# Bias rows fetched to three partition groups, and routed rows placed by a turned table of ranks

## The chip, the core and the metric

The kernel runs on one core of a Trainium2 chip. The metric is the device time of one execution in microseconds (us), as the median of several runs. The engines of the core are TensorE (PE, with its weight loads as PEld), VectorE (DVE), ScalarE (ACT), GpSimd (POOL) and SyncE (SP, which here only issues DMAs); 16 DMA engines move data between the chip's memory (HBM) and the on-chip memory (SBUF).

## What is computed

One layer of a decoder trunk for 512 prompt tokens and 32 sample tokens (544 rows of 1024 numbers): a mixer of gated convolution and windowed attention, then a mixture of experts, then a gated projection and a last norm. The change lies in the experts:

```python
logits = x @ w_router + b_router                  # 544 x 32
top_v, top_i = lax.top_k(logits, 4)               # 4 of 32 experts for each token
gate = softmax(top_v)
h = (xb @ w_up[e] + b_up[e]).reshape(rows, 1024, 2)
x_glu = minimum(h[..., 0], 7.0)
x_lin = clip(h[..., 1], -7.0, 7.0)
act = x_glu * sigmoid(1.702 * x_glu) * (x_lin + 1)
y = act @ w_down[e] + b_down[e]                   # summed over the 4 experts, times gate
```

`w_up` of one expert is 1024 x 2048 in float32 (8 MB), `w_down` 1024 x 1024 (4 MB). In all 384 MB of expert weights are read once. 544 tokens to 4 experts each are 2176 routed rows, 68 for an expert on the mean. The router worked out for these inputs gives between 54 and 85 rows to an expert, so that every expert is one block of at most 96 (`CAP`) rows and there are 32 blocks.

## The kernel before

Everything is written out by hand, engine by engine, with semaphores; nothing reorders it.

**Blocks.** One block is one expert with up to 96 rows. TensorE's `body(i)` does the up product of block i (8 chunks of 1 MB of `w_up`, `up_chunk`, L2262) and then the down product of block i-1 (4 chunks of 1 MB of `w_down`, `down_chunk`, L2272). Four column groups of 32 are used: three hold the 96 rows for three quarters of the columns, the fourth holds the last quarter. Before chunk 0 three bias products (L2259) start the three PSUM banks: a stationary `bsel` of 8 x 128 and the moving `bup` of 8 x 512, both on partitions 0 to 7. `bup` holds 4 rows of the high part of the expert's bias and 4 rows of its rest, 2 KB each.

**Weights.** Twelve buffers `raw` of 1 MB each are a ring. SP's `body(i)` first waits until the up product of the block before has used chunk 0 (so that `bup` is free too), issues the two transfers of `bup` (L598, 4 partitions x 2 KB each), and then one chunk at a time as TensorE frees its buffer (L610). Before the first block the same is done outside the loop: `bup` at L575, chunks 6 and 7 at L577, the down chunks at L579, chunk 3 at L581. At block 20 (`STASH`) the first three chunks were fetched ahead.

**Rows.** Each token's place in its expert's block is its rank there (how many tokens before it chose the same expert). DVE compares a table `iota` (0 to 127 in each partition) with the ranks (L1511, L1516, L1591); TensorE multiplies the result with token numbers, and partition p gets the number of the token with rank p. GpSimd gathers the rows of a block by these numbers from HBM into `xg` (`rows_from`, L692: an indirect DMA over 96 partitions, 4 KB each), and scatters the block's results `yrow` back to HBM (`rows_to`, L703). A partition without a token gets a number beyond the table and its row is skipped: it moves nothing. With 68 tokens partitions 0 to 67 carry rows and 68 to 95 none.

**After the blocks** come the last down product, the fetch of the gate weights (`w_ple_chunks`, L634 to L638), and the final stage by tiles of 128 tokens.

Of the kernel before, what the change touches and what calls it, by code (L numbers as in the profile page):

```python
# [13 lines left out]
F32 = mybir.dt.float32  # L14
F32R = mybir.dt.float32r
# [3 lines left out]
ACT = mybir.ActivationFunctionType  # L19
AX_X = mybir.AxisListType.X  # L20

P = 128
D = 1024
# [4 lines left out]
T = SEQ + TS  # L28
NT = 5
# [12 lines left out]
NEXP, TOPK = 32, 4  # L42
FF = D
# [13 lines left out]
SETS = 3  # L57
CAP = 32 * SETS
# [30 lines left out]
def build(nc, A, O):  # L89

    with ExitStack() as ctx:
# [114 lines left out]
        which = at("which", [P, NB], F32, R2 + 7168)  # L206
        plain = at("plain", [P, NB], F32, R2 + 7424)
        dstf = at("dstf", [P, NB], F32, R2 + 7680)
        bup = at("bup", [8, 512], F32R, R2 + 5120)
        bsel = at("bsel", [8, SETS, P], F32R, R2 + 35328)  # L210
        bself = at("bself", [8, SETS * P], F32, R1 + 16384)
        hot0 = at("hot0", [P, NT, P], F32, R2 + 7168)
        ent0 = at("ent0", [P, NT], F32, R2 + 9728)
        pad0 = at("pad0", [P, 1], F32, R2 + 9760)
# [254 lines left out]
        def _(sp):  # L469
# [79 lines left out]
            for i in range(NT):  # L549
                if i == 1:  # L550
                    sp.wait_ge(tr_done, NT + 1)
                    sp.dma_start(raw[2][:], w_up[0, 2]).then_inc(landed[2], 16)
                if i == NT - 1:

                    sp.wait_ge(tiles_done, TB)
                    sp.dma_start(iota[:], A["c_iota"]).then_inc(io_in, 16)
                    sp.dma_start(bself[:], A["c_bsel"]).then_inc(io_in, 16)
                    for m in (4, 5):
                        sp.dma_start(raw[m][:], w_up[0, m]).then_inc(landed[m], 16)
                rows = slice(P * i, P * i + ROWS[i])  # L560
# [12 lines left out]
            sp.wait_ge(b_out, 32)  # L573
            for j in range(2):
                sp.dma_start(bup[4 * j:4 * j + 4].bitcast(F32), bs_dram[0, j, 0:2 * FF].rearrange("(q n) -> q n", n=512)).then_inc(bup_in, 16)  # L575
            for m in (6, 7):
                sp.dma_start(raw[m][:], w_up[0, m]).then_inc(landed[m], 16)  # L577
            for c in range(DNC):
# [14 lines left out]
            def body(i, first):  # L593
                e_cur, e_prev = expert_of(i), expert_of(i - 1)

                sp.wait_ge(tiles_done, TB + 1 if first else TB + 12 * i - 15)
                for j in range(2):
                    sp.dma_start(bup[4 * j:4 * j + 4].bitcast(F32),  # L598
                                 bs_dram[bass.ds(e_cur, 1), j, 0:2 * FF].rearrange("e (q n) -> (e q) n", n=512)).then_inc(bup_in, 16)
                for l in range(UPC if first else BLK):  # L600
                    if not first and isinstance(i, int) and i == STASH and l < 3:
                        continue
                    sp.wait_ge(tiles_done, TB + l + 1 if first else TB + 12 * i - 16 + l + 1)
                    if first:
                        src = w_up[1, l]
                    elif l < UPC:
                        src = w_up[bass.ds(e_cur, 1), l].rearrange("e p n -> (e p) n")
                    else:
                        src = w_dn[bass.ds(e_prev, 1), l - UPC].rearrange("e p n -> (e p) n")
                    sp.dma_start(raw[l][:], src).then_inc(landed[l], 16)  # L610
# [141 lines left out]
        def _(act):  # L752
# [265 lines left out]
            act.wait_ge(io_in, 32)  # L1018
            nc.scalar.activation(bsel[:].rearrange("r b m -> r (b m)"), bself[:], ACT.Copy).then_inc(b_rnd, 1)
            pp_copy(2)  # L1020
            pp_copy(3)
            act.wait_ge(tr_done, NT + 2)
# [141 lines left out]
        def _(dve):  # L1164
# [326 lines left out]
            for i in range(NT):  # L1491
# [10 lines left out]
                if i == 1:  # L1502
# [5 lines left out]
            dve.wait_ge(io_in, 32)  # L1508
            dve.wait_ge(rk_mm, 1)
            place = ps[:, 0, 0:NT * NEXP].rearrange("p (i e) -> p i e", e=NEXP)  # L1510
            nc.vector.tensor_tensor(hot0[:], iota[:].unsqueeze(1).broadcast_to([P, NT, P]),  # L1511
                                    place[:, :, 0].unsqueeze(2).broadcast_to([P, NT, P]), ALU.is_equal).then_inc(hot_done, 1)

            nc.vector.tensor_tensor(over[:], ps[:, 0, 200:201].broadcast_to([P, 2]), code[:, 1:3], ALU.is_gt).then_inc(r_step, 1)
            nc.vector.tensor_tensor(ent1[:], mask[:, :, 1], tok1[:].rearrange("p (i k) -> p i k", k=TOPK)[:, :, 0], ALU.mult)
            nc.vector.tensor_tensor(hot1[:], iota[:].unsqueeze(1).broadcast_to([P, NT, P]),  # L1516
                                    place[:, :, 1].unsqueeze(2).broadcast_to([P, NT, P]), ALU.is_equal).then_inc(hot_done, 1)
            dve.wait_ge(r_step, b + 1)
            nc.vector.tensor_tensor(kov[:], over[:], code[:, 3:5], ALU.mult).then_inc(r_step, 1)
# [67 lines left out]
            def slot_hots(tiles):  # L1587

                for i in tiles:
                    mine = slice(TOPK * i, TOPK * i + TOPK)  # L1590
                    nc.vector.tensor_tensor(rank1[:, mine, :], iota[:].unsqueeze(1).broadcast_to([P, TOPK, P]),  # L1591
                                            slot[:, mine].unsqueeze(2).broadcast_to([P, TOPK, P]), ALU.is_equal).then_inc(rank_hot, 1)

            def slot_table():
# [253 lines left out]
        def _(pe):  # L1848
# [407 lines left out]
            def up_chunk(k, xT, w):  # L2256
                if k == 0:
                    for b in range(SETS):
                        mmul(ps[:, b, :], bsel[:, b, :], bup[:], start=True, stop=False)  # L2259
                for b in range(SETS):  # L2260
                    for j, g, q in groups(b):
                        ins = mmul(ps[32 * j:32 * j + 32, b, :], xT[:, k, 32 * g:32 * g + 32], w[:, 512 * q:512 * q + 512],  # L2262
                                   start=False, stop=(k == UPC - 1))
                ins.then_inc(tiles_done, 1)
# [43 lines left out]
            for k in range(UPC):  # L2308
                pe.wait_ge(landed[k], 16 * used[k] + 16)
                if k == 0:  # L2310
                    pe.wait_ge(b_rnd, 2)
                    pe.wait_ge(bup_in, 32)
                    pe.wait_ge(xh_done, 1)
                up_chunk(k, xT, raw[k])
            pe.wait_ge(pp_ev, NT)
# [3 lines left out]
            def body(i, first, late=False):  # L2319
                stash = isinstance(i, int) and i == STASH  # L2320
                for l in range(UPC):
                    if stash and l < 3:
                        pe.wait_ge(ahead_in, 48)
                    else:
                        pe.wait_ge(landed[l], 16 * (used[l] - (lead[l] if late else 0)) + 16 * i + 16)
                    if l == 0:
                        pe.wait_ge(bup_in, 32 * i + 32)
# [188 lines left out]
def constants():  # L2516
# [22 lines left out]
    bsel = np.zeros((8, SETS, P))  # L2539
    for b in range(SETS):  # L2540
        bsel[[b, 4 + b], b, 0:CAP] = 1
        bsel[[SETS, 4 + SETS], b, CAP:] = 1
    out = {
        "c_fold": np.tile(np.eye(TS), (4, 1)),
        "c_ident": np.eye(P), "c_negd": negd, "c_biass": bias, "c_tok": tok, "c_code": code,
        "c_tri": p < np.arange(P)[None, :], "c_ones": np.ones((P, P)),
        "c_pad": TOPK * KROWS + 1 + p, "c_zero": np.zeros((T, D)), "c_bsel": bsel.reshape(8, SETS * P),
        "c_io16": np.broadcast_to(np.arange(MAXOVER), (P, MAXOVER)), "c_io32": np.broadcast_to(np.arange(NEXP), (P, NEXP)),
        "c_iota": np.broadcast_to(np.arange(P), (P, P)),
    }  # L2550
    return {k: np.ascontiguousarray(v.astype(f)) for k, v in out.items()}
```

## Time and profile before

| | us |
|---|---|
| median of 3 runs (lowest, highest) | 1536.05 (1535.56, 1536.28) |
| the profiled execution's own time | 1538.34 |
| its span in the profile | 1536.5 |
| TensorE busy | 1496.2 (97%) |
| VectorE busy | 731.9 (48%) |
| ScalarE busy | 243.2 (16%) |
| GpSimd busy | 103.1 (7%) |
| moved by DMA | 492.04 MB, mean 320 GB/s |

The span is one execution from its first to its last instruction; 1.84 us lie around it. The blocks of the experts take from about 400 to 1442 us. Busy times are shares of the whole span and say little about what sets the end: in the blocks both TensorE and the DMA engines are busy nearly all the time. Which of them sets the pace has to be read from who waits for whom, and from how long a transfer takes from issue to landing.

### The profile page before, as it was taken

Reading aid. Unit: us, or ns where it says so; the run is one execution under the profiler, and the core shown is the slowest. Engines: PE = TensorE matmul, PEld = TensorE weight load, DVE = VectorE, ACT = ScalarE, POOL = GpSimd, SP = SyncE. Lnnn points to the kernel's source line nnn. Section 1 sums busy time; section 2 is a strip of 40 time slices with the busy share of each in tenths; the row PEclk is TensorE's granted clock in tenths of the full one; section 3 lists DMA queues with packets and bytes.
Section 4 is the critical chain, followed back from the end, with each engine's and each line's share of the span. In section 5 each row is a group of like instructions: output and inputs, shape, how many; then the busy total and the mean of one; then the engine's idle time right before and its main releaser. Section 6 shows DMA issues by size and latency. Waiting matters only on the chain.

```text
span 1536.5 us, 38278 instructions
## 1 busy us (share of the span) xinstructions
PE 1496.2 (97%) x16304; PEld 854.4 (56%) x16304; DVE 731.9 (48%) x1619; ACT 243.2 (16%) x443; POOL 103.1 (7%) x136
## 2 busy tenths in 40 slices
PE   8999999999999999999999999999999999999697
PEld 7999999998543334433344333443334433334396
DVE  5457333353545434554345543455434554336584
ACT  5433323232200000000000000000000000001244
POOL 1000000000000000000000000000000000000050
PEclk9999999999999999999999999999999999999899
DMA  7411922352999999999999999999999999999841
GB/s 262 157 56 55 306 93 83 114 212 106 374 407 403 408 407 410 407 398 404 408 410 407 400 402 407 402 388 398 407 411 400 404 396 402 401 404 383 315 159 46
DMA packets 83474, 492.04 MB, mean 320 GB/s; under 512 B 13950, under 2 KB 19174, under 8 KB 30052
## 3 DMA queue, kind: packets, MB, share of 16 engines
q1 hardware_dynamic: 76260, 473.51, 78.4%
q0 software_dynamic: 7056, 17.56, 3.3%
q8 instruction: 49, 0.80, 0.2%
q14 instruction: 13, 0.11, 0.0%
q10 hardware_dynamic: 96, 0.07, 0.0%
HBM read 478.45 MB, written 29.79 MB: 331 GB/s over the span
## 4 chain that ended last, share of the span: by engine, by line
PE 76%; DMA 10%; DVE 5%; SPq 4%; ACT 2%; issue 1%; POOL 0%; DVEq 0%; ACTq 0%
PE ps L2262 36%; PE ps L2272 18%; PE ps L1913 9%; DMA raw<-w_up 6%; PE ps L2103 3%; SPq L610 2%; DMA raw<-w_ple_chunks 2%; PE ps L1853 1%; PE ps L2259 1%; PE ps L1854 1%; PE ps L1855 1%; DVE hq L1731 1%; PE ps L1977 1%; ACT S L836 1%; SPq L598 1%
## 5 line engine op out<-in xcount | busy, mean ns | idle before, releaser
L2262 PE MATMUL ps<-raw,xT 128*32 128x512 f32 x6072 | 660.7, 593 | 2.9 <-DMA raw<-w_up 2.7
L2262 PEld LDWEIGHTS ps<-raw,xT 128*32 128x32 f32 x6072 | 192.2, 110 | 454.4 <-issue 423.7
L2272 PE MATMUL ps<-raw,acT 128*32 128x256 f32 x6144 | 338.1, 379 | 3.1 <-DMA raw<-w_down_rows 3.1
L2272 PEld LDWEIGHTS ps<-raw,acT 128*32 128x32 f32 x6144 | 199.4, 110 | 149.0 <-issue 18.3
L1626 DVE TENSOR_SCALAR gl<-ps 128x256 f32<-128x256 f32 x96 | 34.8, 418 | 451.0 <-ACT gl L1009 451.0
L1659 DVE STREAM_TRANSPOSE acT<-arow 32x192 f32<-32x192 f32 x512 | 189.3, 370 | 7.4
L1650 DVE STREAM_TRANSPOSE xT<-xg 32x256 f32<-32x256 f32 x372 | 161.9, 435 | 13.8 <-DMA xg<-m_rows,ius 8.2
L1009 ACT ACTIVATE gl<-ps 128x256 f32<-128x256 f32 x96 | 29.9, 384 | 662.3 <-PE ps L2262 662.3
L1913 PE MATMUL ps<-aTh,wh 128*128 128x272 f32 x512 | 107.3, 291 | 1.5 <-DVE qTl L1317 1.0
L1913 PE MATMUL ps<-aTh,wl 128*128 128x272 f32 x512 | 106.0, 288 | 0.0
L1913 PE MATMUL ps<-aTl,wh 128*128 128x272 f32 x512 | 105.6, 288 | 0.0
L1168 DVE TENSOR_TENSOR wl<-raw,wh 128x2048 fp32r<-128x2048 f32 x21 | 48.1, 2290 | 80.4 <-ACT wh L756 80.4
L1913 PEld LDWEIGHTS ps<-aTh,wh 128*128 128x128 f32 x512 | 80.2, 188 | 2.8 <-DVE wl L1168 1.3
L1639 DVE TENSOR_SCALAR yrow<-ps,gside 32x256 f32<-32x256 f32 x93 | 45.6, 490 | 75.3 <-PE ps L2272 74.4
L1913 PEld LDWEIGHTS ps<-aTl,wh 128*128 128x128 f32 x512 | 80.5, 188 | 0.0
L1913 PEld LDWEIGHTS ps<-aTh,wl 128*128 128x128 f32 x512 | 80.0, 189 | 0.0
L1014 ACT ACTIVATE yrow<-ps,gcol 96x768 f32<-96x768 f32 x31 | 27.8, 897 | 294.6 <-PE ps L2272 294.6
L692 POOL DMA_INDIRECT xg<-m_rows,iug x29 | 28.7, 991 | 387.7 <-DVE iug L1531 361.2
L697 POOL COPY iug<-rowi 128x1 uint32 x28 | 9.3, 331 | 574.0 <-DVE xT L1650 574.0
L756 ACT ACTIVATE wh<-raw 128x2048 fp32r<-128x2048 f32 x21 | 40.1, 1911 | 20.7 <-PE ps L1913 11.4
L703 POOL DMA_INDIRECT y_rows<-yrow,ius x30 | 28.4, 947 | 160.2 <-issue 160.2
L1853 PE MATMUL ps<-gate_h,nTh 128*128 128x256 f32 x128 | 38.2, 299 | 0.2 <-DVE nTl L1783 0.2
(385 smaller groups left out, 1310.3 us busy)
## 6 DMA issues: line engine op xcount, KB each, us to landing
raw<-w_up SPq DMA_DIRECT2D x253, 1024.0 KB, 21.9
raw<-w_down_rows SPq DMA_DIRECT2D x128, 1024.0 KB, 23.9
raw<-w_mix SPq DMA_DIRECT2D x25, 1024.0 KB, 4.9
y_rows<-c_zero SPq DMA_DIRECT2D x4, 2176.0 KB, 21.6
yk<-y_rows SPq DMA_DIRECT2D x8, 1024.0 KB, 11.3
raw<-w_ple_chunks SPq DMA_DIRECT2D x4, 1024.0 KB, 27.6
ahead<-w_up SPq DMA_DIRECT2D x3, 1024.0 KB, 15.2
xin<-x_prompt SPq DMA_DIRECT2D x4, 512.0 KB, 6.3
```

The costliest lines, as they stand in the source:

```text
L610: sp.dma_start(raw[l][:], src).then_inc(landed[l], 16)
L756: nc.scalar.activation(wh[slot][:], raw[s][:], ACT.Copy).then_inc(rounded, 1)
L1168: nc.vector.tensor_tensor(wl[slot][:], raw[s][:], wh[slot][:].bitcast(F32), ALU.subtract)\
L1626: nc.vector.tensor_scalar(gl[:, 1, b, :], src, LIMIT + 1.0, 1.0 - LIMIT, ALU.min, ALU.max).then_inc(lin_done, 1)
L1639: ins = nc.vector.tensor_scalar(yrow[32 * g:32 * g + 32, SETS * LB:], ps[CAP:P, 3 + g, 0:LB], gside[CAP:P, g, bass.ds(b, 1)], None, ALU.mult)
L1650: ins = nc.vector.transpose(dst[32 * r:32 * r + 32, :, 32 * g:32 * g + 32], xg[32 * g:32 * g + 32, :].rearrange("p (k n) -> p k n", n=P)[: ...
L1659: ins = nc.vector.transpose(dst[32 * r:32 * r + 32, :, 32 * g:32 * g + 32], arow[32 * g:32 * g + 32, :].rearrange("p (k n) -> p k n", n=P) ...
L1853: mmul(out, ah, bh, start=first, stop=False)
L1913: ins = mmul(out[:, 512 * b:512 * b + HALF], w, a[:, k, HALF * b:HALF * b + HALF], start=(k == 0 and a is aTh and w is lh), stop=(k == KT ...
L2103: ins = mmul(out[:, 512 * b:512 * b + HALF], w, y[:, CT * r + k, HALF * b:HALF * b + HALF], start=(k == 0 and w is lh and y is yTh), stop= ...
L2262: ins = mmul(ps[32 * j:32 * j + 32, b, :], xT[:, k, 32 * g:32 * g + 32], w[:, 512 * q:512 * q + 512], start=False, stop=(k == UPC - 1))
L2272: ins = mmul(ps[32 * j:32 * j + 32, bank + b, 0:LB], a, raw[slot][:, D * (k % 2) + LB * q:D * (k % 2) + LB * q + LB], start=(k == 0), stop ...
```

## The change

1. `bup` becomes 96 partitions high. Each of its two transfers is issued three times, to partitions 32b (b = 0, 1, 2), so that six transfers of 4 x 2 KB stand where two stood, for each block. The semaphore's counts follow (`32 * SETS`, with `SETS` = 3).
2. `bsel` has the selecting rows of bank b at partitions 32b to 32b+7, and the bias product of bank b takes `bsel` and `bup` from there.
3. A new table `turn` (64 KB, one more transfer) takes the place of `iota` in the three comparisons that place rows. Column c of it, below 96, holds c // 6 + 16 * (c % 6). So rank 0 goes to partition 0, rank 1 to partition 6, rank 15 to partition 90, rank 16 to partition 1. `iota` is kept for the last stage (L1707).

```diff
+        turn = at("turn", [P, P], F32, R2 + 13312)
+        bup = at("bup", [32 * SETS, 512], F32R, R2 + 5120)
+        bsel = at("bsel", [32 * SETS, P], F32R, R2 + 35328)
...
                     sp.dma_start(iota[:], A["c_iota"]).then_inc(io_in, 16)
+                    sp.dma_start(turn[:], A["c_turn"]).then_inc(io_in, 16)
                     sp.dma_start(bself[:], A["c_bsel"]).then_inc(io_in, 16)
...
             for j in range(2):
-                sp.dma_start(bup[4 * j:4 * j + 4].bitcast(F32), bs_dram[0, j, 0:2 * FF].rearrange("(q n) -> q n", n=512)).then_inc(bup_in, 16)
+                for b in range(SETS):
+                    sp.dma_start(bup[32 * b + 4 * j:32 * b + 4 * j + 4].bitcast(F32), bs_dram[0, j, 0:2 * FF].rearrange("(q n) -> q n", n=512))\
+                      .then_inc(bup_in, 16)
...
-            nc.vector.tensor_tensor(hot0[:], iota[:].unsqueeze(1).broadcast_to([P, NT, P]),
+            nc.vector.tensor_tensor(hot0[:], turn[:].unsqueeze(1).broadcast_to([P, NT, P]),
...
                     for b in range(SETS):
-                        mmul(ps[:, b, :], bsel[:, b, :], bup[:], start=True, stop=False)
+                        mmul(ps[:, b, :], bsel[32 * b:32 * b + 8, :], bup[32 * b:32 * b + 8, :], start=True, stop=False)
...
+    each = CAP // 16
+    turn = np.where(np.arange(P) < CAP, np.arange(P) // each + 16 * (np.arange(P) % each), np.arange(P))
```

SP's queue before the first block, before the change (`raw` are the weight buffers, the number behind is the buffer's):

```order
L575 DMA bup<-bias_parts 4x512 x2
L577 DMA raw_55<-w_up 128x2048
L577 DMA raw_56<-w_up 128x2048
L579 DMA raw_57<-w_down_rows 128x2048
L579 DMA raw_58<-w_down_rows 128x2048
```

And of the changed kernel, at the same place:

```order
L578 DMA bup<-bias_parts 4x512 x6
L581 DMA raw_55<-w_up 128x2048
L581 DMA raw_56<-w_up 128x2048
L583 DMA raw_57<-w_down_rows 128x2048
L583 DMA raw_58<-w_down_rows 128x2048
```

Four more transfers stand ahead of the chunks 6 and 7 and the first down chunks. In the loop of the blocks SP's queue reads, before the change (an ISA row works out an address):

```order
L598 ISA
L598 DMA bup<-bias_parts 4x512
L598 ISA
L598 DMA bup<-bias_parts 4x512
L610 ISA
L610 DMA raw_49<-w_up 128x2048
```

and after it:

```order
L603 ISA
L603 DMA bup<-bias_parts 4x512 x3
L603 ISA
L603 DMA bup<-bias_parts 4x512 x3
L615 ISA
L615 DMA raw_49<-w_up 128x2048
```

The six stand ahead of chunk 0 of the next block. No other engine's instructions change their order.

## Rows read from the trace of the kernel before

**Rows 1.** The page's slices: 40 equal parts of the span, tenths; GB/s moved.

```profile
PE   8999999999999999999999999999999999999697
DMA  7411922352999999999999999999999999999841
```

**Rows 2.** The chain of waits around 800 us: start us, us, what.

```profile
813.85 0.89 PE ps L2259 x3
814.74 20.74 PE ps L2262 x192
835.47 10.36 PE ps L2272 x192
845.83 0.89 PE ps L2259 x3
```

**Rows 3.** Busy times by stretch: granted clock, DMA share, GB/s stand last.

```profile
387.00:390.00 3.00, 3.00 (x20) 2.66 (x18) 1.51 (x4) 1.43 (x2) 0.00 (x0) 1.00 0.55 125
390.00:400.00 10.00, 9.98 (x61) 8.32 (x62) 8.09 (x33) 2.06 (x2) 1.18 (x1) 1.00 1.00 387
...
750.00:1190.00 440.00, 440.00 (x5282) 175.36 (x5285) 201.71 (x506) 25.65 (x56) 32.90 (x54) 1.00 1.01 402
1190.00:1390.00 200.00, 197.17 (x2382) 77.29 (x2378) 91.51 (x229) 11.00 (x24) 14.67 (x24) 1.00 1.01 401
```

**Rows 4.** Weight chunks issued in 562:594, 914:946 and 1304:1337, from issue to landing.

```profile
DMA to landing us min/median/max: 14.4/15.2/17.3
...
DMA to landing us min/median/max: 23.4/26.0/26.5
...
DMA to landing us min/median/max: 24.0/28.5/29.9
```

**Rows 5.** Waits in 430:1190 and 1190:1390: us in total, times, longest.

```profile
PEld ps L2262 <- DMA raw<-w_up: 0.9, 3, 0.3
...
PEld ps L2262 <- DMA raw<-w_up: 26.0, 35, 1.4
```

**Rows 6.** SP's queue from 1267 us on: start us, us, line, what.

```profile
1267.30 3.66 SPq L598 DMA_DIRECT2D bup<-bias_parts  x2
1271.14 18.08 SPq L610 DMA_DIRECT2D raw<-w_up  x8
...
1304.07 18.08 SPq L610 DMA_DIRECT2D raw<-w_up  x8
```

**Rows 7.** The page's DMA queues: packets, MB, share of 16 engines (q1: SP, q0: GpSimd).

```profile
q1 hardware_dynamic: 76260, 473.51, 78.4%
q0 software_dynamic: 7056, 17.56, 3.3%
```

**Rows 8.** The page's DMA issues: count, KB each, us to landing.

```profile
raw<-w_up SPq DMA_DIRECT2D x253, 1024.0 KB, 21.9
...
bup<-bias_parts SPq DMA_DIRECT2D x64, 8.0 KB
```

**Rows 9.** The bias products and a like product of 128x512: ns min/median/max; chain.

```profile
L2259 PE MATMUL ps<-bup,bsel x96: 384/392/496, 402.8 to 1395.3; 8*128 8x512 f32 x96
...
388.61 0.23 PE ps L1854
```

**Rows 10.** SP's queue before the first block.

```profile
379.34 0.33 SPq L556 DMA_DIRECT2D iota<-c_iota  x1
379.72 0.33 SPq L557 DMA_DIRECT2D bself<-c_bsel  x1
380.09 0.80 SPq L559 DMA_DIRECT2D raw<-w_up  x2
380.94 2.11 SPq L566 DMA_DIRECT2D h_rows<-hrow  x4
384.78 2.71 SPq L572 DMA_DIRECT2D m_rows<-mrow  x4
387.53 0.66 SPq L575 DMA_DIRECT2D bup<-bias_parts  x2
388.24 0.83 SPq L577 DMA_DIRECT2D raw<-w_up  x2
```

**Rows 11.** The chain at both ends of the blocks: start us, us, what.

```profile
400.80 10.79 DMA raw<-w_up
...
1416.30 27.65 DMA raw<-w_ple_chunks
```

More of the change, by code:

```diff
@@ L208, in build @@
         dstf = at("dstf", [P, NB], F32, R2 + 7680)
-        bup = at("bup", [8, 512], F32R, R2 + 5120)
-        bsel = at("bsel", [8, SETS, P], F32R, R2 + 35328)
-        bself = at("bself", [8, SETS * P], F32, R1 + 16384)
+        turn = at("turn", [P, P], F32, R2 + 13312)
+        bup = at("bup", [32 * SETS, 512], F32R, R2 + 5120)
+        bsel = at("bsel", [32 * SETS, P], F32R, R2 + 35328)
+        bself = at("bself", [32 * SETS, P], F32, R1 + 16384)
         hot0 = at("hot0", [P, NT, P], F32, R2 + 7168)
@@ L597, in body @@
                 for j in range(2):
-                    sp.dma_start(bup[4 * j:4 * j + 4].bitcast(F32),
-                                 bs_dram[bass.ds(e_cur, 1), j, 0:2 * FF].rearrange("e (q n) -> (e q) n", n=512)).then_inc(bup_in, 16)
+                    for b in range(SETS):
+                        sp.dma_start(bup[32 * b + 4 * j:32 * b + 4 * j + 4].bitcast(F32),
+                                     bs_dram[bass.ds(e_cur, 1), j, 0:2 * FF].rearrange("e (q n) -> (e q) n", n=512)).then_inc(bup_in, 16)
                 for l in range(UPC if first else BLK):
@@ L1017, in _ @@
             pp_copy(1)
-            act.wait_ge(io_in, 32)
-            nc.scalar.activation(bsel[:].rearrange("r b m -> r (b m)"), bself[:], ACT.Copy).then_inc(b_rnd, 1)
+            act.wait_ge(io_in, 48)
+            nc.scalar.activation(bsel[:], bself[:], ACT.Copy).then_inc(b_rnd, 1)
             pp_copy(2)
@@ L1507, in _ @@
             nc.vector.tensor_tensor(ent0[:], mask[:, :, 0], tok1[:].rearrange("p (i k) -> p i k", k=TOPK)[:, :, 0], ALU.mult)
-            dve.wait_ge(io_in, 32)
+            dve.wait_ge(io_in, 48)
             dve.wait_ge(rk_mm, 1)
             place = ps[:, 0, 0:NT * NEXP].rearrange("p (i e) -> p i e", e=NEXP)
-            nc.vector.tensor_tensor(hot0[:], iota[:].unsqueeze(1).broadcast_to([P, NT, P]),
+            nc.vector.tensor_tensor(hot0[:], turn[:].unsqueeze(1).broadcast_to([P, NT, P]),
                                     place[:, :, 0].unsqueeze(2).broadcast_to([P, NT, P]), ALU.is_equal).then_inc(hot_done, 1)
@@ L1515, in _ @@
             nc.vector.tensor_tensor(ent1[:], mask[:, :, 1], tok1[:].rearrange("p (i k) -> p i k", k=TOPK)[:, :, 0], ALU.mult)
-            nc.vector.tensor_tensor(hot1[:], iota[:].unsqueeze(1).broadcast_to([P, NT, P]),
+            nc.vector.tensor_tensor(hot1[:], turn[:].unsqueeze(1).broadcast_to([P, NT, P]),
                                     place[:, :, 1].unsqueeze(2).broadcast_to([P, NT, P]), ALU.is_equal).then_inc(hot_done, 1)
@@ L1590, in slot_hots @@
                     mine = slice(TOPK * i, TOPK * i + TOPK)
-                    nc.vector.tensor_tensor(rank1[:, mine, :], iota[:].unsqueeze(1).broadcast_to([P, TOPK, P]),
+                    nc.vector.tensor_tensor(rank1[:, mine, :], turn[:].unsqueeze(1).broadcast_to([P, TOPK, P]),
                                             slot[:, mine].unsqueeze(2).broadcast_to([P, TOPK, P]), ALU.is_equal).then_inc(rank_hot, 1)
@@ L2311, in _ @@
                     pe.wait_ge(b_rnd, 2)
-                    pe.wait_ge(bup_in, 32)
+                    pe.wait_ge(bup_in, 32 * SETS)
                     pe.wait_ge(xh_done, 1)
@@ L2326, in body @@
                     if l == 0:
-                        pe.wait_ge(bup_in, 32 * i + 32)
+                        pe.wait_ge(bup_in, 32 * SETS * i + 32 * SETS)
                         pe.wait_ge(lin_done, SETS * i)
@@ L2538, in constants @@
     code[:, 4] = p[:, 0] + LAPS * NEXP + 1
-    bsel = np.zeros((8, SETS, P))
+    bsel = np.zeros((SETS, 32, P))
     for b in range(SETS):
-        bsel[[b, 4 + b], b, 0:CAP] = 1
-        bsel[[SETS, 4 + SETS], b, CAP:] = 1
+        bsel[b, [b, 4 + b], 0:CAP] = 1
+        bsel[b, [SETS, 4 + SETS], CAP:] = 1
+    each = CAP // 16
+    turn = np.where(np.arange(P) < CAP, np.arange(P) // each + 16 * (np.arange(P) % each), np.arange(P))
     out = {
@@ L2546, in constants @@
         "c_tri": p < np.arange(P)[None, :], "c_ones": np.ones((P, P)),
-        "c_pad": TOPK * KROWS + 1 + p, "c_zero": np.zeros((T, D)), "c_bsel": bsel.reshape(8, SETS * P),
+        "c_pad": TOPK * KROWS + 1 + p, "c_zero": np.zeros((T, D)), "c_bsel": bsel.reshape(32 * SETS, P),
         "c_io16": np.broadcast_to(np.arange(MAXOVER), (P, MAXOVER)), "c_io32": np.broadcast_to(np.arange(NEXP), (P, NEXP)),
-        "c_iota": np.broadcast_to(np.arange(P), (P, P)),
+        "c_iota": np.broadcast_to(np.arange(P), (P, P)), "c_turn": np.broadcast_to(turn, (P, P)),
     }
```

## The prediction

> **What bounds the kernel now.** I read the slices first: over the stage of the blocks, 400 to 1442 us, TensorE and the DMA engines both stand at nine tenths [rows 1], so the shares don't decide it. Next the chain of waits. Around 800 us it holds nothing but TensorE: 0.89 us for three bias products, 20.74 for the up product, 10.36 for the down product, and the next block starts 31.98 us after this one [rows 2]. Read alone that says that TensorE is the bound and that every part of a us off the bias products counts 32 times. The third view corrects it. A weight chunk takes 15.2 us from issue to landing at 562 us and 26.0 at 914, and near the end 28.5 [rows 4]. Between the first two lie 11 blocks, so the wait in the queue grows by 10.8 / 11 = 0.98 us a block: TensorE asks for a block every 31.98 us, and the DMA engines need 31.98 + 0.98 = 32.96 us for it. Their share says the same, 1.01 of 16 engines with no hole in it [rows 3]. Until 1190 us TensorE lives on the lead of its twelve buffers and waits only 0.9 us for weights; from there on it waits 26.0 us in 200 [rows 5], and the blocks start 1304.07 - 1271.14 = 32.93 us apart [rows 6], the DMA's pace. Since the DMA engines never run dry after 390 us, it is their work, from 390 us to the landing of the last chunks, that sets the end; the chain enters and leaves the blocks by landings too [rows 11]. The granted clock is 1.00 in all of it [rows 3].
>
> **The change part by part.**
>
> *The bias products on TensorE.* Three products take 0.89 us in the chain; a product of the same 128x512 shape advances the chain by 0.23 us in a row of such [rows 9]. If three on different partitions run side by side, two of them vanish, 2 x 0.23 = 0.46 us a block, 32 x 0.46 = 14.7 us in all; if they don't, 0. Either way I cost it at nothing, and the work that hides it is the DMA's: TensorE would ask for a block every 31.52 us instead of 31.98, the wait in the queue would grow by 1.4 us a block instead of 0.98, and the twelve buffers' lead would be used up sooner: from 15.2 us at 562 to the 28.5 of the end in nine blocks, near 850 us instead of 1190. Were that cover gone, the 14.7 us would show.
>
> *The bias copies on the DMA engines.* 64 transfers become 192 [rows 8]. For each block four more copies of 4 rows, 2 KB each. Such a copy has four rows, so it lies on four engines at most, and every copy has the same shape. No row prices a 2 KB packet. From below it is 0, if the packet slips in where its engine would have idled; from the rate of queue q1, 78.4% of 16 x 1536.5 us for 473.51 MB, which is 40.7 us a MB [rows 7], 2 KB cost 0.083 us; a full row (next paragraph) is the upper end, 0.189. I take 0.083, the nearest in kind. If the same four engines get them each time: 4 x 0.083 = 0.33 us a block there, 31 x 0.33 = 10.3 us; between 0 and 23.
>
> *The turned table.* The 63 indirect transfers (32 gathers, 31 scatters) have 7056 packets [rows 7], 112 each: 96 rows and 16 that close it, one for each engine. So an indirect transfer is cut over 16 engines, six places each. If the six are neighbours, as the new table supposes, then with 68 rows eleven engines have six rows to move and the last four none; turned, rank r goes to engine r mod 16, and each has four or five. Price of a row: 17.56 MB are 4287 rows, and q0 took 3.3% of 16 x 1536.5 us = 811 us [rows 7], 0.189 us a row. With the counts of these inputs the first four engines have 4.6 to 4.8 rows in a transfer instead of 6, and the fifth to the ninth 4.2 to 4.5. On the first four that is 2 x 1.3 = 2.6 rows a block less, 0.49 us; on the next five 3.4 less, 0.64 us. Over 31 blocks 15.2 and 19.9 us.
>
> *Both together.* A chunk has landed when its last engine is through, so the block's pace is that of the engine with the most work. Which engines take the bias copies is not to be seen in any row. If it's the first four, they lose 0.49 and gain 0.33: -0.16 us a block, 31 x 0.16 = 4.9 us off. If it's engines that had few rows, the most loaded fall by 0.49 or more, 15 us. If the rows were even on the engines already, only the price is left, + 10. What speaks for the first: the blocks' pace of 32.96 must be that of engines with six rows a transfer, and the engines that come first in a cut of 96 are those that come first in a cut of four. What speaks against: the mean share of 1.01 [rows 3] shows no engine idle, which four engines without rows should be. I take -4.9, and keep -15 and +10 as ends.
>
> The Trainium skill, *DMA: Bandwidth & Descriptors*, in "Why a DMA increments its semaphore by 16 and not by 1", states that a transfer issued by SP runs on the largest number of engines up to 16 that divides its slowest dimension, and on the lowest-numbered ones. By that rule the four-row copies all lie on engines 0 to 3, those that keep a fifth row where a count isn't a multiple of 16, and it speaks against the change: the sum by it is the -4.9, without it the -15.
>
> *The start of the stage.* Between 387 and 390 us the DMA engines are half idle (share 0.55, after 390 us 1.00) [rows 3]: SP has just come through the small transfers of the last tile and issues `bup` at 387.53, two in 0.66 us, and only then chunk 6 at 388.24 [rows 10]. Four more issues at 0.33 put chunk 6, 7 and all down chunks 1.3 us later into an empty queue. All that follows is a queue without a hole, so this moves the end by + 1.3 us. The issue of `turn` (0.33 at L556's place) falls into SP's wait between 383.05 and 384.78 [rows 10] and costs nothing; its 64 KB, and 36 KB more of `bsel`, are 0.25 us of transfer ahead of that hole, and hide in it.
>
> *SP in the loop.* Four more issues, 1.3 us, ahead of chunk 0. While the queue has 10 us and more in it, nobody waits. Nothing in SP's work is behind them but chunk 0, whose landing has time.
>
> Sum against the profiled execution: 1538.34 - 4.9 + 1.3 = 1534.7; it stands 2.3 us above the median, and the terms are differences, so for the median 1536.05 - 4.9 + 1.3 = 1532.45, in round numbers **1532.5 us**.
>
> **The rivals.**
>
> *A. The copies are nearly free or lie elsewhere.* The pace falls by the rows' share alone: 1536.05 - 15.2 + 1.3 = 1522. For it: small packets may fill gaps. Against: there are no gaps, and four rows have to lie somewhere.
>
> *B. TensorE's gain comes through.* If the DMA's need falls under 31.52 us a block, the blocks run at TensorE's pace. That takes off 14.7 us and what TensorE waits today, about 20: near 1502. Against it: the DMA would have to lose 1.4 us a block, and the whole of the rows is 12 x 0.189 = 2.3. The Trainium skill, *TensorE: Matmul & The Clock Gate*, in "Why this matters for your kernels", holds that products over few partitions, put on different groups of 32, run concurrently (3.07 times for four); by that rule TensorE gains what the sum hides, and the result would be this rival's.
>
> *C. A wash.* The rows bring less or the copies cost more. A row of 4 KB at q1's rate is 0.167 us instead of 0.189, which makes 13.5 of the 15.2; a copy at 0.11 makes 13.6 of the 10.3. Between these it comes out at 1534 to 1538.
>
> *D. Slower: the rows are even already.* If the 96 places are dealt to the engines in another way, turning them brings nothing, and the copies' 10.3 us stay on four engines: 1536.05 + 10.3 + 1.3 = 1547.6. The share of 1.01, with no engine idle, speaks for it; against it, the need of 32.96 us a block is hard to reach with 8.5 rows to an engine. It decides where the place of a row among the 96 doesn't set its engine.
>
> *E. Slower: SP's issues in the full queue.* From 1200 us on the two issues of `bup` take 3.66 us instead of 0.66 [rows 6, 10], because the queue takes no more. Were that a price for each transfer and not a wait for room, four more would cost 7 us a block. Even at the plain 0.33 each, where SP is in the chain, 1.3 us over the 18 blocks behind 850 us give 24, which against the -4.9 leaves about 1555. It decides when the queue counts transfers rather than bytes. Against it: an engine with work queued has no need of SP's haste.
>
> **How the numbers follow.** The forecast has 52%: 1532.5, its own range 1527 to 1536. A has 13%, B 3%, C 19%, D 8%, E 5%. A measurement of this kernel can tell about 0.2%, 3.07 us, from no change: faster means under 1532.98. Of the forecast's 52 I put 33 under that and 19 within; A and B are faster, 16; C is 18 within and 1 slower; D and E are slower. That gives faster 49%, same 37%, slower 14%. The range from 1520 to 1540 leaves out B, D and E, 16%, and a little of A.
>
> **What would show it right or wrong.** In the changed kernel's chain at 800 us the bias products should stand with about 0.45 us and the blocks 31.5 us apart. TensorE's waits for weights should begin near 850 us instead of 1190, with a total above 26 us, and the last blocks should be about 32.8 us apart. If these are 31.5 apart and TensorE hardly waits, B is right; 32.4, A; 33.0 or more, C, D or E, and E if SP's rows stand in the chain with more than before while the DMA share falls under 1.00. Chunk 6 should be issued near 389.5 us, and the weights of the first block land 1.3 us later. The forecast is wrong if gathers are not cut six by six, or if the copies lie on engines with few rows.

## The result: 2.6 us slower, and what the trace of the changed kernel shows

The changed kernel takes 1538.9 us (median of 20 runs, 1535.5 to 1544.48), beside 1536.26 for the kernel before on the same chip (20 runs, 1533.93 to 1539.68). The ratio is 1.0018, with a 95% interval of 1.001 to 1.0026: slower by 1.5 to 4.0 us. The forecast was 1532.5, so 3.6 us faster. The sign was wrong, and the size of what was missed is 6.4 us. The profiled execution of the changed kernel stands at 1537.02 us with a span of 1535.2.

In this part and in the next the same views are read as ahead of the prediction, now of the changed kernel. The chain of waits around 800 us (start us, us, what), which answers to [rows 2]:

```profile
810.09 0.44 PE ps L2264 x2
810.52 20.74 PE ps L2267 x192
831.26 10.36 PE ps L2277 x192
```

The three bias products (L2264) now advance the chain by 0.44 us instead of 0.89, and the up and down products take what they took. A block costs TensorE 31.54 us instead of 31.98. One product lasts longer than before, since three are under way at once (ns min/median/max; before, 392 at the median [rows 9]):

```profile
L2264 PE MATMUL ps<-bup,bsel x96: 463/497/501, 401.2 to 1394.6; 8*128 8x512 f32 x96
```

So this part of the change does what it says. The waits of TensorE for weights in 750:1190 and then in 1190:1390 (us in total, times, longest) show where it went, beside [rows 5]:

```profile
PEld ps L2267 <- DMA raw<-w_up: 26.5, 35, 1.6
...
PEld ps L2267 <- DMA raw<-w_up: 25.7, 36, 1.7
```

Before, TensorE waited 0.9 us for weights in the first of these stretches. Now it waits 26.5 there: the lead of the twelve buffers is used up earlier, and what the bias products gave back is waited away. These waits say that the DMA engines are the bound. The busy times by stretch (granted clock, DMA share, GB/s last) show TensorE busy for 435.22 us of 440 instead of all of them, and a DMA share as before [rows 3]; that share says little by itself, as e9 will show:

```profile
387.00:390.00 3.00, 3.00 (x21) 2.76 (x20) 2.78 (x11) 0.11 (x1) 0.00 (x0) 1.00 0.50 105
400.00:430.00 30.00, 27.78 (x237) 11.05 (x235) 8.59 (x19) 4.14 (x7) 1.23 (x1) 0.94 1.01 406
750.00:1190.00 440.00, 435.22 (x5291) 170.49 (x5287) 200.87 (x504) 24.75 (x55) 32.69 (x53) 1.00 1.01 406
1190.00:1390.00 200.00, 193.48 (x2354) 74.99 (x2350) 90.09 (x226) 10.99 (x24) 14.66 (x24) 1.00 1.01 400
```

SP's queue ahead of the first block and late in the blocks (start us, us, line, what), beside [rows 10] and [rows 6]:

```profile
383.03 2.73 SPq L574 DMA_DIRECT2D m_rows<-mrow  x4
385.80 2.01 SPq L578 DMA_DIRECT2D bup<-bias_parts  x6
387.84 0.83 SPq L581 DMA_DIRECT2D raw<-w_up  x2
...
1267.75 5.13 SPq L603 DMA_DIRECT2D bup<-bias_parts  x6
...
1300.81 4.96 SPq L603 DMA_DIRECT2D bup<-bias_parts  x6
1305.96 14.39 SPq L615 DMA_DIRECT2D raw<-w_up  x8
...
1333.66 5.26 SPq L603 DMA_DIRECT2D bup<-bias_parts  x6
```

Six issues take 2.01 us where two took 0.66, so chunk 6 goes out 1.35 us later than it could. It doesn't go out later by the clock of the trace, 387.84 against 388.24 us, because SP comes to `m_rows` 1.75 us earlier in this execution (383.03 against 384.78). Counted from the issue of `iota` (377.58 here, 379.34 before), it is 10.26 us instead of 8.90. Late in the run a block starts 1300.81 - 1267.75 = 33.06 us after the last one; before it was 32.93. The forecast said 32.8. The chain enters and leaves the blocks by landings, as before [rows 11]:

```profile
399.05 12.53 DMA raw<-w_up
...
1416.94 25.48 DMA raw<-w_ple_chunks
```

One more view will be needed below, the page's queue line of q1 (packets, MB, share), which was 76260 packets and 473.51 MB before [rows 7]:

```profile
q1 hardware_dynamic: 77524, 474.66, 78.4%
```

These are 1264 packets more. The table `turn` accounts for 144 (128 rows and 16 packets that close the transfer, as in a gather [rows 7]) and the taller `bsel` for 96; the remaining 1024 over the 128 new copies are 8 packets for a copy of four rows.

### The profile page after: what moved, and what is told of

Read it like the earlier page. It is cut to its first block, busy times and chain, and to the rows that moved or that the text cites. A ratio compares the mean times of both kernels' runs of the same rounds, so it can differ in the third digit from the quotient of the medians.

```text
span 1535.2 us, 38515 instructions
## 1 busy us (share of the span) xinstructions
PE 1486.7 (97%) x16304; PEld 845.7 (55%) x16304; DVE 733.5 (48%) x1619; ACT 242.8 (16%) x443; POOL 100.7 (7%) x136
## 4 chain that ended last, share of the span: by engine, by line
PE 63%; SPq 16%; DMA 10%; DVE 5%; issue 3%; ACT 2%; DVEq 0%; ACTq 0%
PE ps L2267 27%; PE ps L2277 12%; SPq L615 12%; PE ps L1918 10%; DMA raw<-w_up 8%; PE ps L2108 3%; SPq L603 3%; PE ps L1858 2%; DMA raw<-w_ple_chunks 2%; PE ps L1859 2%; PE ps L1860 2%; DVE hq L1736 1%; PE ps L1982 1%; ACT S L841 1%; SPq L595 1%
## 5 line engine op out<-in xcount | busy, mean ns | idle before, releaser
L2277 PEld LDWEIGHTS ps<-raw,acT 128*32 128x32 f32 x6144 | 199.6, 110 | 146.9 <-issue 17.7
```

Of the source, the lines that this page charges most:

```text
L2277: ins = mmul(ps[32 * j:32 * j + 32, bank + b, 0:LB], a, raw[slot][:, D * (k % 2) + LB * q:D * (k % 2) + LB * q + LB], start=(k == 0), stop ...
```

## The experiments

Each was timed against the kernel before on the same chip, and the differences below are from that one's median, measured beside it: 1536.29 us for e1 to e4, 1537.81 for e5 to e8, 1536.45 for e9, and 1535.72 for e10 and e11. Theory 1 (T1) is the prediction's: the block's pace is that of the DMA engine with the most work, the four-row copies lie on the first four engines, and these have the fullest share of gathered rows. T2 is that SP's issues, or the number of transfers in the queue, set the time. Runs on different chips are compared by these differences.

**e1, the copies alone.** The table of ranks is left in its plain order.

```diff
-    turn = np.where(np.arange(P) < CAP, np.arange(P) // each + 16 * (np.arange(P) % each), np.arange(P))
+    turn = np.arange(P)
```

> The changed kernel with a table in plain order (rank r goes to partition r, as before), so the six bias transfers for a block stand alone. Theory 1 (the pace is the work of the engines that carry six rows a transfer, and the copies lie on four of them): 4 packets more of 0.083 us for each of 31 blocks and the late start of 1.3 us, nothing given back: 1536.3 + 10.3 + 1.3 = 1548, between 1544 and 1552. Theory 2 (what the change costs is SP's issue time, and the rows' places bring nothing): as the changed kernel, 1539. Theory 3 (the copies cost nothing, and the turned table is what made it slower): 1534 to 1536.

It took 1557.05 us (1550.55 to 1562.98, 6 runs; ratio 1.0129, 1.0102 to 1.0157), 20.8 us slower than before. Less the 1.3 us of the late start, 19.5 us / 124 = 0.157 us a copy, where the prediction took 0.083. The interval of this run is 4 us to either side, which is 0.03 us a copy.

**e2, the turned table alone.** The bias rows are fetched once and the products stand one after the other, as in the kernel before; only the table is turned.

```diff
-    for b in range(SETS):
-        sp.dma_start(bup[32 * b + 4 * j:32 * b + 4 * j + 4]...).then_inc(bup_in, 16)
+    sp.dma_start(bup[4 * j:4 * j + 4]...).then_inc(bup_in, 16)
...
-    mmul(ps[:, b, :], bsel[32 * b:32 * b + 8, :], bup[32 * b:32 * b + 8, :], start=True, stop=False)
+    mmul(ps[:, b, :], bsel[:, b, :], bup[:], start=True, stop=False)
```

> The kernel before with only the turned table: bias fetched once, bias products as before. Theory 1: the most loaded engines move 2.6 to 3.4 rows less for each block, 0.49 us or more, so the DMA needs about 32.4 us a block, near TensorE's own 31.98: 1536.3 - 15 = 1521, between 1516 and 1527. Theory 2 and theory 3: 1535 to 1539, the table brings nothing or costs a little.

1521.88 us (1518.3 to 1523.14, 6 runs; ratio 0.99, 0.9884 to 0.9916), 14.4 us faster. Its chain in the blocks holds TensorE alone, 812.46 - 780.47 = 31.99 us a block (start us, us, what):

```profile
780.47 0.89 PE ps L2261 x3
781.36 20.74 PE ps L2264 x192
802.10 10.36 PE ps L2274 x192
812.46 0.89 PE ps L2261 x3
```

So the gathered rows do lie unevenly on the engines in the kernel before, and half of this change is worth 14 us.

**e3, the table mirrored.** The changed kernel, with the engines that get a fifth row at the other end, away from the copies.

```diff
-    turn = np.where(np.arange(P) < CAP, np.arange(P) // each + 16 * (np.arange(P) % each), np.arange(P))
+    turn = np.where(np.arange(P) < CAP, 15 - np.arange(P) // each + 16 * (np.arange(P) % each), np.arange(P))
```

> The changed kernel with the turned table mirrored: rank r goes to the engine 15 - (r mod 16) instead of r mod 16, so that the odd fifth rows lie on the last engines and the first four have 3.8 to 4.0 rows in a transfer instead of 4.6 to 4.8. Number of transfers, bytes and SP's issues are the same. Theory 1 (copies on the first four engines): 0.8 row x 2 x 0.19 = 0.30 us a block off the engines that set the pace, 31 x 0.30 = 9.4 us under the changed kernel's 1538.9: 1529.5, between 1526 and 1533. Theory 2: 1539. If the copies lie on the last engines: slower than the changed kernel, 1548.

1531.42 us (1524.91 to 1533.88, 9 runs; ratio 0.9961, 0.9946 to 0.9975), 4.9 us faster than before and 7.5 faster than the changed kernel. Its instructions and transfers are the same in kind, number and size; nothing but the engine on which a row falls differs. That speaks for T1, and T2 has no way to explain it. It shows that the first engines have more to do beside the gathered rows than the last ones. That this is the bias copies is argued: no run mirrors the table without any bias transfer.

**e4, three transfers of eight rows.** The bias parts are laid out in HBM so that the eight rows of a block are contiguous.

```diff
-    for j in range(2):
-        for b in range(SETS):
-            sp.dma_start(bup[32 * b + 4 * j:32 * b + 4 * j + 4]..., bs_dram[bass.ds(e_cur, 1), j, 0:2 * FF]...)
+    for b in range(SETS):
+        sp.dma_start(bup[32 * b:32 * b + 8]..., bs_dram[bass.ds(e_cur, 1), 0:2]...)
```

> The changed kernel with the bias parts laid out in HBM so that the eight rows of a block are one run, fetched by three transfers of 8 partitions instead of six of 4. The same bytes; if eight rows go to eight engines, each of the first eight has 3 packets a block instead of 6 on the first four. Theory 1: 3 x 0.083 = 0.25 us a block less on the first four, 7.7 us, and 1 us of the late start back: 1538.9 - 8.7 = 1530, between 1526 and 1534. Theory 2 (SP's issue time): half of what the issues cost, 1537.6. If all eight rows still lie on four engines or fewer: no gain but the start, 1538.

1535.72 us (1532.88 to 1537.8, 12 runs; ratio 0.9992, 0.9981 to 1.0002), 0.6 us under before and 3.2 under the changed kernel, where theory 1 expected 1530. A miss that e10 and e11 take up again.

The first four left the question of why a copy costs 0.157 us, twice its bytes' share. The next four split the price in two. They stand here in the order in which they are compared. e5 and e7 leave the later experts' bias out of the banks b = 1 and 2, wholly or for the most part, and serve for timing alone.

**e5, tiny copies.** The same transfers, 64 bytes a row instead of 2 KB.

```diff
+    w = 512 if b == 0 else 16
-    sp.dma_start(bup[32 * b + 4 * j:32 * b + 4 * j + 4].bitcast(F32), ...)
+    sp.dma_start(bup[32 * b + 4 * j:32 * b + 4 * j + 4, 0:w].bitcast(F32), ...[:, 0:w])
```

> The changed kernel, but from the second block on the four extra transfers of a block carry rows of 64 bytes instead of 2 KB (the copies at partitions 32 and 64 keep the first block's bias rows beyond their first 16 columns, so the bias of sets 1 and 2 is wrong). The number of transfers, the issues and TensorE's side-by-side products are those of the changed kernel. Theory P (a copy costs by its bytes): the four transfers become nearly free, and the time is that of the kernel without them (e7), near 1519. Theory F (a small transfer has a fixed price on its engines, whatever it carries): the time stays near 1538, e7 is alone at the bottom. Between: the share of the way from 1538.9 down to e7 is the bytes' share; by the rate of queue q1 (0.083 of the 0.157 us that the first runs measured) about half, 1529.

**e7, no copies after the first block.**

```diff
     for j in range(2):
-        for b in range(SETS):
-            sp.dma_start(bup[32 * b + 4 * j:32 * b + 4 * j + 4]...).then_inc(bup_in, 16)
+        sp.dma_start(bup[4 * j:4 * j + 4]...).then_inc(bup_in, 16)
```

> The changed kernel, but the copies at partitions 32 and 64 are fetched for the first block alone (sets 1 and 2 use the first expert's bias rows afterwards, so their bias is wrong): turned rows, side-by-side bias products, and no extra transfer from the second block on. Theory 1 with the price measured so far (0.157 us a copy, DMA need 33.1 - 4 x 0.157 = 32.5 us a block): still the DMA's pace, 1518 to 1520, the landing of a chunk growing through the run. If the turned rows alone were held by TensorE at 31.99 us a block, with the DMA able to do more (their chunks land in a steady 11 to 12 us), TensorE's 0.45 us a block comes through wholly or in part: 1508 to 1514, and the price of the copies is then above 0.157, (1538.9 - 1511) / 31 / 4 = 0.22 us.

e5 took 1529.69 us (1528.46 to 1532.08, 6 runs; ratio 0.9948, 0.9936 to 0.996), e7 1520.08 (1519.4 to 1520.25, 4 runs; ratio 0.9884, 0.987 to 0.9899). Against before these are -8.1 and -17.7, and the changed kernel is +2.6. From e7 to e5, 124 transfers (four a block, 31 blocks) of next to no bytes add 9.6 us: **0.077 us each**. From e5 to the changed kernel their bytes add 10.7 us: **0.087 us each**. By the intervals of the ratios each of the two steps is known to 2 or 3 us, which is 0.02 us a transfer. The second is the prediction's 0.083 by the rate of q1. The first was not in its sum at all. The queue lines of the two pages (packets, MB, share) show what such a transfer is made of; e7 first, then e5:

```profile
q1 hardware_dynamic: 76532, 473.64, 78.4%
```

```profile
q1 hardware_dynamic: 77524, 473.68, 78.3%
```

The two differ by 992 packets and 0.04 MB. Over 124 transfers that is 8.0 packets each, and a copy has only four rows. The other four are packets that close the transfer, one for each engine that it lies on, as the 112 packets of a 96-row gather have 16 of them [rows 7]. So a copy puts two packets on each of four engines, the row and the one that closes it. But the packets' own times don't fill the 0.077 us. In the records of e5's trace a packet of 4 bytes in q1 lasts 9 ns at the median and one of the 64-byte rows 11 ns, 0.020 us together; the other 0.057 us stands in no packet of the copy. For the bytes the records agree: a 2 KB packet lasts 84 ns at the median in the changed kernel. What a small transfer costs beside its packets, and on which engines, no run here shows.

e7 answers the other question too. It has the side-by-side products and no copies, and TensorE hardly waits for weights before 1390 us (0.9 us in all), and its blocks cost TensorE 0.45 us less than e2's, 14 us over 31 blocks; yet it is only 3.3 us further below the kernel before than e2 (-17.7 and -14.4). The landing of chunks issued in 434:466 and in 784:816 (us) says why; e2 first, then e7:

```profile
DMA to landing us min/median/max: 9.7/10.0/10.1
...
DMA to landing us min/median/max: 12.9/13.6/13.8
```

```profile
DMA to landing us min/median/max: 10.4/10.5/10.5
...
DMA to landing us min/median/max: 18.4/18.9/19.3
```

The stretches are eleven blocks apart, and both lie ahead of block 20, where three chunks had been fetched ahead and the wait drops. e2's wait in the queue grows by 3.6 / 11 = 0.33 us a block over TensorE's 31.99, e7's by 8.4 / 11 = 0.76 over 31.53: the DMA engines need 32.3 us a block in both. The kernel before, read in the same way, grows from 12.1 to 21.9, 0.89 over 31.98: 32.9. TensorE's gain becomes queue, and the queue has to be worked off at the end.

**e6, copies fetched and not used.** e2 with all six bias transfers; the products still read partitions 0 to 7, one after the other.

```diff
+    for b in range(SETS):
+        sp.dma_start(bup[32 * b + 4 * j:32 * b + 4 * j + 4]...).then_inc(bup_in, 16)
...
     mmul(ps[:, b, :], bsel[:, b, :], bup[0:8, :], start=True, stop=False)
```

> Turned table and all six bias transfers, but TensorE's three bias products run one after the other from partition 0, as before the change (the copies are fetched and not used). TensorE asks for a block every 31.99 us again. If the time of the changed kernel is set by the engines that carry the copies (theory 1), TensorE's pace doesn't matter: 1537 to 1540, with waits for weights that begin later than at 850 us. If the copies are harmless by themselves and it is the faster asking of TensorE with a fuller queue that slows the transfers down (theory U), it falls to that of turned rows alone, 1522 to 1526.

1540.03 us (1537.82 to 1541.87, 12 runs; ratio 1.0018, 1.0009 to 1.0028), the same ratio as the changed kernel's. In its chain the bias products take the old 0.89 us (start us, us, what), and the time isn't changed by it:

```profile
814.45 0.89 PE ps L2264 x3
815.34 20.74 PE ps L2267 x192
```

So the faster asking of TensorE neither gains nor loses anything in the changed kernel, and the copies alone take it from e2's 14.4 us under the kernel before to 2.2 above.

**e8, the copies made by ScalarE.** The bias rows are fetched once a block, as before the change, and ScalarE copies them to partitions 32 and 64.

```diff
+    def copy_bias(i):
+        act.wait_ge(bup_in, 32 * i + 32)
+        for b in range(1, SETS):
+            nc.scalar.activation(bup[32 * b:32 * b + 8, :], bup[0:8, :].bitcast(F32), ACT.Copy).then_inc(spread, 1)
...
     silu(i, TB + 12 * i + 4)
+    copy_bias(i + 1)
...
     pe.wait_ge(bup_in, 32 * i + 32)
+    pe.wait_ge(spread, 2 * i + 2)
```

> A version that computes everything: bias rows fetched once a block as before, and ScalarE copies them from partitions 0 to 7 to 32 to 39 and 64 to 71, after its SiLU of the block before; TensorE's products side by side, rows turned. ScalarE is busy 25 us in 440, so two copies a block hide. If the DMA's extra transfers are what the change lost (theory 1), it is within 2 us of e7: 1508 to 1520 by the two cases told there, faster than both kernels. If some other part of the side-by-side products costs (a rival), it stays above 1522.

1519.99 us (1519.2 to 1525.45, 5 runs; ratio 0.9894, 0.9878 to 0.991), 17.8 us faster than before, and within 0.1 of e7.

**e9, e8 with the mirrored table.** The edit of the table is e3's.

> e8 (bias rows fetched once a block, copied by ScalarE, TensorE's products side by side) with the mirrored table of ranks: rank r goes to place 6 x (15 - r mod 16) + r div 16, so the last engines get the fifth row where a count isn't a multiple of 16, and the first four, which carry the two bias transfers of a block, have the fewest rows. Theory: the pace is that of the engine with the most work. The first four lose up to half a row a transfer there (2 x 0.5 x 0.189 = 0.19 us a block), and the last four, which carry no bias transfer, have 2 x 0.15 = 0.3 us a block less than the first four had in e8. So 0.2 to 0.3 us a block off 1520.0: 31 x 0.2 = 6 to 9 us, 1511 to 1514; not under 1507, where TensorE's own 31.53 us a block is the bound. Rival: bias transfers and rows don't add up on the same engines, and it stays at 1520.

1512.44 us (1509.69 to 1517.95, 5 runs; ratio 0.9848, 0.9827 to 0.987), 24.0 us faster than the kernel before, and the best of all that were run. The profiled execution shows the chain at the start of the blocks and at 808 us (start us, us, what), TensorE's stretch 750:1190, and ScalarE's copies by line (count, busy us, mean ns):

```profile
399.93 0.63 ACT bup L1010
400.56 0.02 issue
400.59 0.64 ACT bup L1010
...
808.14 0.44 PE ps L2270 x2
808.58 20.74 PE ps L2273 x192
```

```profile
750.00:1190.00 440.00, 440.00 (x5410) 175.47 (x5406) 205.69 (x515) 43.23 (x84) 34.18 (x56) 1.00 1.01 411
```

```profile
L1010 ACT ACTIVATE bup<-bup 8x512 fp32r<-8x512 f32 x28 | 17.6, 628 | 0.7
```

TensorE is busy in all of the 440 us and the DMA engines move 411 GB/s instead of 402 [rows 3]. ScalarE pays 1.26 us a block, hidden in every block but the first, where it stands in the chain.

**e10 and e11, eight-row transfers once more.** e10 is e8 with the two bias transfers of a block made one of eight rows, e11 is e4 with the mirrored table. The edits are e4's and e3's.

> e8 (turned rows, bias fetched once, ScalarE's copies) with the two four-row bias transfers of a block made one of eight rows, by e4's layout of the bias parts in HBM; the table isn't mirrored. Additive theory (each transfer costs each engine it lies on 0.16 us a row, eight rows lie on eight engines): the first four engines lose 0.16 us a block, 31 x 0.16 = 5 us: 1515. If eight rows don't spread over eight engines, or a transfer costs more there (as e4, which brought 3 us where the same sum gave 15, could mean): 1518 to 1521.

> e4 (the changed kernel with three eight-row bias transfers a block instead of six four-row ones) with the mirrored table of e3. Additive theory: engines 0 to 7, which take the bias rows, have the fewest gathered rows, three bias rows each, and come out where the first four of e7 were: about 1520. If the eight-row form costs more than the sum says, as in e4, the gain over e3 (1531.4) is as small as e4's over the changed kernel, 3 us: 1528.

e10 took 1518.31 us (1516.58 to 1518.48, 5 runs; ratio 0.988, 0.9866 to 0.9893): 17.4 us under before, where e8 was 17.8 under. It gained nothing of the 5 us, though these two runs leave some 3 us to either side. e11 took 1524.44 (1520.62 to 1527.8, 6 runs; ratio 0.9924, 0.9907 to 0.9941): 11.3 us under before and 6.4 better than e3, about half of what the sum said. Against e4 the mirrored table alone brings it 10.7 us. In e4, e10 and e11 alike, a sum in which an engine's time is its own rows and transfers added up gives more than the runs.

One way out is closed by the queue line of e4's page:

```profile
q1 hardware_dynamic: 77652, 474.66, 78.5%
```

These are 128 packets more than in the changed kernel, and all 128 belong to the new layout: each of the two transfers that write the bias parts to HBM now has 96 rows of 4 KB where it had 32 of 12 KB. The three eight-row transfers therefore have as many packets for a block as the six four-row ones, 48: eight rows and eight closing packets each, so they do lie on eight engines. The packets are the same in number, and the time is nearly the same too, in e4 as in e10. A price that goes by the packets of the queue, on whichever engines they lie, would explain these two, but not e11's 6.4 us. No run here tells that from a price of the eight-row form itself. It stays open, and with it whether the price of a copy is paid on its own four engines alone.

## Where the prediction was right and where it failed

**TensorE's bias products, right.** 0.46 us a block fewer was forecast, with 31.52 us between blocks; the chain shows 0.44 us left and 31.54. Costed at nothing because the DMA hides it: right, and e6 shows it by itself, since the time doesn't change when the gain is taken away. The waits for weights were to begin near 850 us with more than 26 us in all. There are 26.5 us in 750:1190 alone, none of this kind before 900 us and 6.3 in 900:950: they begin some 50 us later than forecast.

**The bias copies, the step that failed.** The prediction chose 0.083 us a copy, "the nearest in kind", from q1's bytes and time. Its sum of 4 x 0.083 x 31 = 10.3 us should have been 20.4 (the 2.6 us of the result less e7's -17.7, rounded), 0.164 us a copy: 0.087 for the bytes and 0.077 for the transfer. The 0.083 was right for the bytes; the term for the transfer itself was put at nothing without a reason. The bounds, 0 and 23 us, held it; the value within them did not. A rate read from a queue of 1 MB transfers says nothing of what an 8 KB transfer adds beside its bytes: 1 MB there is one transfer, and in copies of 8 KB it is 128. A row could have warned of it: the prediction itself took 16 of the 112 packets of a gather as closing ones, "one for each engine" [rows 7], and then counted a copy as four packets where it is eight. It could not have given the price, since the packets' own times make up 0.020 of the 0.077 us. Where the rest arises stays open.

**The rows, right in kind, 4 us too small.** 15.2 us were forecast for the first four engines. The table alone gives 14.4 with TensorE at its own bound of 31.99 us a block; with that bound lifted (e7, less the 1.3 us of late issues) it is 19.0, 0.61 us a block against 0.49. The need of the DMA engines falls from 32.9 to 32.3 us a block by the landings. The assumption that a gather is cut into sixteen neighbouring sixes is borne out by the table's effect and by that of its mirror image, which moves nothing else; no view shows the cut itself.

**Which engines take the copies, borne out in part.** The prediction put them with the rows on the first four engines. Mirroring brings 7.5 us with the copies (e3) and 6.2 with the two bias transfers alone (e8 to e9, each against its own kernel before), so the first engines do carry more. The four extra copies hardly change what the mirror brings, and the eight-row transfers don't follow the sum by engines, so that the whole price falls on these four isn't shown. The Trainium skill, *DMA: Bandwidth & Descriptors*, "Why a DMA increments its semaphore by 16 and not by 1", names the lowest-numbered engines for such a transfer, and the count of eight packets to a four-row copy agrees with the four engines that it gives.

**The start, right in the trace, not seen in the time.** Chunk 6 was to be issued 1.3 us later; six issues take 1.35 us more than two did, and counted from `iota` chunk 6 goes out 1.36 us later. The absolute 389.5 us was off, since SP came there earlier in this execution. That it costs 1.3 us at the end no run shows: e7 has the late issues and e8 hasn't, and they lie 0.1 us apart, though ScalarE's first copies, 1.27 us, stand in the chain of e8's kind (e9's chain above). What wasn't foreseen is a granted clock of 0.94 in 400:430, where TensorE was busy 27.78 us of 30: the clock stood at its lower level, 1.2 GHz, for 3.4 us from 411.7 us on and at 2.4 for the rest, after TensorE had waited 12.53 us for the first block's weights. The wait alone isn't the reason, since e7 waits 12.49 us at the same place and has 1.00 there.

**The rivals.** D, slower because the rows are even already, came out nearest in sign and is false in its reason: they are uneven, and e2 shows it. C, the wash between 1534 and 1538, was right that the copies cost more and wrong that the rows bring less; it let the copy cost 0.11 us and stopped short of 0.164. E, SP in a full queue, had one of its two signs: the page's chain gives SP 16% where it was 4% before. The other, a DMA share under 1.00, is missing, and the experiments exclude it: six `bup` issues in the full queue take 5.0 to 5.3 us and two took 3.66, not three times as much, and with the same issues e3 is 7.5 us faster than the changed kernel and e1 18.2 slower. Its last words, that the queue counts transfers and not bytes alone, do hold in part: that is the 0.077 us. B, TensorE's gain coming through, needed the DMA's need below 31.52, and even without any copy it is 32.3.

Put together with the measured sizes: -19.0 for the rows, +20.4 for the copies and the estimated +1.3 for the start make +2.7, and +2.6 was measured. The copies' size is taken from the same result and so closes the sum by itself; the independent reading is e1, 0.157 us a copy without the turned table, which makes 19.5 and a sum of +1.8.

## What to carry to other kernels

A small transfer on a DMA queue that never runs dry costs its bytes and, about as much again here (8 KB), a fixed price; put both into the sum, and take the second from a run with tiny transfers, since neither a rate of large transfers nor a count of packets gives it. When the DMA engines are the bound, ask how each transfer falls on the sixteen engines before you ask how many bytes there are: dealing the rows out in turn was worth 14 us here, and putting the odd ones away from the first engines another 6 to 11 (e8 to e9, the changed kernel to e3, e4 to e11), by a table of constants. A copy of a few rows to other partitions can be made by an idle engine (0.63 us each on ScalarE, hidden) instead of being fetched again, and only with the DMA's load down by both did TensorE's side-by-side products show: e9 is 24.0 us under the kernel before where e2, which TensorE held at 31.99 us a block, is 14.4 under.

## What was not expected of the hardware

- 124 transfers of four rows of 64 bytes cost 9.6 us on a saturated queue, 0.077 us each, nearly as much as the 8 KB that they carry in the changed kernel (0.087 us). A 64-byte packet and a closing one last 11 and 9 ns at the median in the same trace, a quarter of that.
- The three products of 8 rows that run side by side take 497 ns each instead of 392, and 0.44 us for all three instead of 0.89.
- Eight-row transfers brought less than the additive sum in all three tries (3.2 us for 15 in e4, 0 for 5 in e10, 6.4 for some 11 in e11), though their packets lie on eight engines. The cause is open.
- A share of 1.01 of the sixteen engines [rows 3] doesn't mean that no engine has room: the same share stands over 402 GB/s before and over 411 in e9, in 750:1190.
